# Stores between the weight loads of the last two projections, and another order for the last slab and the last LayerNorm

### Which function is being tuned?

```python
x1 = layer_norm(ALPHA * x + mix, ln1_g, ln1_b)
h, new_ffn = causal_dwconv(x1 @ w_up, s_ffn, fconv_w, fconv_b)      # w_up 2048 x 11008
hg, hv = jnp.split(h, 2, axis=-1)
x2 = layer_norm(ALPHA * x1 + (jax.nn.silu(hg) * hv) @ w_down, ln2_g, ln2_b)   # w_down 5504 x 2048

def layer_norm(x, g, b):
    mu = jnp.mean(x, axis=-1, keepdims=True)
    var = jnp.mean(jnp.square(x - mu), axis=-1, keepdims=True)
    return (x - mu) * lax.rsqrt(var + LN_EPS) * g + b
```

### What was edited?

Three parts. The stores of the states move from behind the last load to between the loads: the SSM states in 16 pieces of 256 KB, one behind each load from the third "up" slab on, then the convolution rows, and the pooling and FFN rows behind a load of the second "down" slab; the FFN rows of the prompt, before in 15 pieces, are one store. In the last "down" slab the k tiles 40, 41 and 42 no longer go to `acc`: `acc` is copied and turned behind k tile 39, and the weights of the last three are the standing operand of small matmuls that add straight into `turned`. The last LayerNorm takes its sums over channels by matmuls on the tiles themselves instead of VectorE's reductions, squares the mean on ScalarE, and splits the last scaling by ScalarE (tiles 0 to 6) and VectorE (7 to 15) instead of VectorE (0 to 8) and GpSimd (9 to 15).

```diff
+STATES_BEHIND = LOAD_OF[LAST["slab", SLAB_OF["up", 2]]]
+ROWS_BEHIND = STATES_BEHIND + 2 * G
+FFN_BEHIND = LOAD_OF[LAST["slab", SLAB_OF["down", 1]]]
...
+LAST_STAGES = (("dve", "last_square"), ("pe", "last_sums"), ("act", "last_mean_square"), ("dve", "last_variance"), ("act", "ln_std"), ("dve", "last_scale"), ("act", "last_affine"))
...
+LAST_DOWN = SLAB_OF["down", 3]
+DIRECT = JF - 3
+ACC_END = LAST["slab", LAST_DOWN] - 2
...
-            sp.wait_ge(st_read, G)
-            sp.dma_start(O["ssm_p"], ssm_out).then_inc(stored, 16)
-            sp.wait_ge(ty_ready, G)
-            sp.dma_start(O["ssm_s"], state).then_inc(stored, 16)
...
-            for rows, signal in zip(ROWS, rows_stored):
-                sp.dma_start(O["ffn_p"][rows], ffn_p[rows]).then_inc(signal, 16)
...
+                g, which = divmod(n - STATES_BEHIND, 2)
+                if 0 <= g < G and which == 0:
+                    sp.wait_ge(st_read, g + 1)
+                    sp.dma_start(O["ssm_p"][:, g], ssm_out[:, g]).then_inc(stored, 16)
+                elif 0 <= g < G:
+                    sp.wait_ge(ty_ready, g + 1)
+                    sp.dma_start(O["ssm_s"][:, g], state[:, g]).then_inc(stored, 16)
+                if n == ROWS_BEHIND:
+                    sp.wait_ge(rows_saved, len(SPLIT_SLABS))
+                    sp.wait_ge(c_conv, 2)
+                    sp.dma_start(O["conv_p"], conv_p).then_inc(stored, 16)
+                    sp.dma_start(O["conv_s"], conv_s).then_inc(stored, 16)
+                if n == FFN_BEHIND:
+                    sp.wait_ge(pool_saved, 1)
+                    sp.dma_start(O["pool"], pool_out).then_inc(stored, 16)
+                    sp.wait_ge(fconv, UP_SLABS)
+                    sp.dma_start(O["ffn_p"], ffn_p).then_inc(stored, 16)
+                    sp.dma_start(O["ffn_s"], ffn_s).then_inc(stored, 16)
...
+            def direct_slot(weights, first, k_tiles):
+
+                for j in range(min(STEP // WIDE, k_tiles - first)):
+                    for t in range(GT):
+                        for half in range(2):
+
+                            at = j * WIDE + t * P + HALF * half
+                            ins = pe.matmul(turn[HALF * half:HALF * (half + 1), t, 0:N], weights[:, at:at + HALF],
+                                            hidden[:, first + j], start=False,
+                                            stop=first + j == k_tiles - 1 and t == GT - 1)
                 ins.then_inc(used, 1)
...
+            def last_sum(out, total, tiles):
+                for h in range(0, P, HALF):
+                    pe.matmul(out[h:h + HALF], share[:, h:h + HALF], total, start=True, stop=False)
+
+                def add_tiles():
+                    for t in range(KT - 4, KT):
+                        for h in range(0, P, HALF):
+                            ins = pe.matmul(out[h:h + HALF], share[:, h:h + HALF], tiles[:, t], start=False, stop=t == KT - 1)
+                    return ins
+                return add_tiles
...
+            def last_affine(n):
+                c = C_LN + 2 * KT * n
+                act.wait_ge(last_scaled, 1)
+                for t in range(BY_ACT.start, BY_ACT.stop):
+                    ins = act.activation(res[:, t], res[:, t], ACT.Identity, bias=par[:, c + KT + t:c + KT + t + 1],
+                                         scale=par[:, c + t:c + t + 1])
+                ins.then_inc(last_act, 1)
...
+            def last_variance(n):
+                dve.wait_ge(last_mean, 1)
+                dve.tensor_copy(lnr[:, 6], last_m).then_inc(last_mean_out, 1)
+                dve.wait_ge(last_mean_out, 1)
+                last_centre(BY_ACT)
+                dve.wait_ge(last_mean_sq, 1)
+                dve.wait_ge(ln_sums_mm, n + 1)
+                dve.scalar_tensor_tensor(out=lnr[:, 9], in0=last_q, scalar=EPS, in1=lnr[:, 8], op0=ALU.add,
+                                         op1=ALU.subtract).then_inc(ln_var, 1)
+                last_centre(BY_DVE_LAST)
+
+            def last_scale(n):
+                dve.wait_ge(ln_sd, n + 1)
+                then(dve.reciprocal(lnr[:, 11], lnr[:, 10]))
+                x, tiles = res[:, BY_ACT], BY_ACT.stop - BY_ACT.start
+                dve.tensor_tensor(x, x, per_token(lnr[:, 11], tiles), ALU.mult).then_inc(last_scaled, 1)
+                x, tiles = res[:, BY_DVE_LAST], BY_DVE_LAST.stop - BY_DVE_LAST.start
+                then(dve.tensor_tensor(x, x, per_token(lnr[:, 11], tiles), ALU.mult))
+                then(dve.tensor_tensor(x, x, ln_columns(n, 0)[:, BY_DVE_LAST], ALU.mult))
+                dve.tensor_tensor(x, x, ln_columns(n, 1)[:, BY_DVE_LAST], ALU.add).then_inc(ln_dve, 1)
```

More of the change, by code:

```diff
@@ L310, with acc_end @@
                ("pool", "ln_scale"))
+LAST_STAGES = (("dve", "last_square"), ("pe", "last_sums"), ("act", "last_mean_square"), ("dve", "last_variance"), ("act", "ln_std"), ("dve", "last_scale"), ("act", "last_affine"))
 AFTER_NORM = dict(
     sum=1, ln_shift=0, ln_first_total=2, ln_first_mean=2, ln_first_centre=3, residual=6, ln_first_square=6,
-    ln_first_squares=7, ln_last=1, ln_sums=0, ln_variance=1, ln_std=2, ln_scale=1)
+    ln_first_squares=7, ln_last=1, ln_sums=0, ln_variance=1, ln_std=2, ln_scale=1,
+    last_square=1, last_sums=0, last_mean_square=1, last_variance=1, last_scale=2, last_affine=3)
+LAST_DOWN = SLAB_OF["down", 3]
+DIRECT = JF - 3
+ACC_END = LAST["slab", LAST_DOWN] - 2
+def acc_end(n):
+    return ACC_END if n == LAST_DOWN else LAST["slab", n]
 FULL_WIDTH = ("dt_turned", "dt_sums", "seg_first", "seg_second", "b_and_rows", "x_turned_first", "x_turned_second")
@@ L345, in plan @@
         e = LAST["slab", n]
+        done = acc_end(n)
         ahead = AHEAD if e < SPLIT_STEPS[-1] else 3
@@ L354, in plan @@
         else:
-            put("act", e + lag, "copy_slab", n)
-        put("pe", e + (0 if normed and i == 3 else lag), "turn_slab", n)
+            put("act", done + lag, "copy_slab", n)
+        put("pe", done + (0 if normed and i == 3 else lag), "turn_slab", n)
         if normed:
@@ L385, in plan @@
                     put(engine, e + AFTER_NORM[name], name, ln)
+        if kind == "down" and i == 1:
+            put("act", e, "last_table", 1)
         if kind == "down" and i == 0:
@@ L389, in plan @@
             ln = 0 if kind == "out" else 1
-            for engine, name in NORM_STAGES:
+            for engine, name in NORM_STAGES if ln == 0 else LAST_STAGES:
                 put(engine, e + AFTER_NORM[name], name, ln)
@@ L526, in bass_hybrid_layer @@
         ffn_s = sb("ffn_rows_s", [UP_SLABS, 4, HALO])
+        share = sb("channel_share", [P])
         place[0] = max(place[0], ssd_end)
@@ L535, in bass_hybrid_layer @@
         y_sums = ssd[:, 0:GT * Q].rearrange("p (t c) -> p t c", c=Q)
-        rows_stored = [sem(f"rows_stored{i}") for i in range(len(ROWS))]
         raw_in = [sem(f"raw_in{i}") for i in range(2 * (RING + SPARE))]
@@ L566, in bass_hybrid_layer @@
                              "ln_sd", "ln_rstd", "ln_dve", "ln_pool"))
+        last_mean, last_mean_out, last_mean_sq, last_scaled, last_act = (
+            sem(n) for n in ("last_mean", "last_mean_out", "last_mean_sq", "last_scaled", "last_act"))
         acc_clear, fold_ready, idle_clear = sem("acc_clear"), sem("fold_ready"), sem("idle_clear")
@@ L581, in bass_hybrid_layer @@
         X1_ORDER = ((slice(1, R), slice(0, Q)), (slice(0, 1), slice(Q, R)), (slice(R, N), slice(R, N)))
-        LN_ORDER = (X1_ORDER, ((slice(0, N), slice(0, N)),))
         LN_PARTS = (slice(0, 4), slice(4, 9), slice(9, KT))
         FIRST, LAST_TILES = slice(0, KT - 4), slice(KT - 4, KT)
+        BY_ACT, BY_DVE_LAST = slice(0, 7), slice(7, KT)
+        last_m, last_q = ssd[:, P:P + N], grp[0][:, 0:N]
         END = N_STEPS + 16
@@ L669, in _ @@
                     sp.dma_start(ffn_in, A["ffn_rows"]).then_inc(ffn_loaded, 16)
-            sp.wait_ge(st_read, G)
-            sp.dma_start(O["ssm_p"], ssm_out).then_inc(stored, 16)
-            sp.wait_ge(ty_ready, G)
-            sp.dma_start(O["ssm_s"], state).then_inc(stored, 16)
[L674 to L680, removed]
-            for rows, signal in zip(ROWS, rows_stored):
-                sp.dma_start(O["ffn_p"][rows], ffn_p[rows]).then_inc(signal, 16)
-            sp.dma_start(O["ffn_s"], ffn_s).then_inc(stored, 16)
-            sp.wait_ge(ln_dve, 4)
-            sp.wait_ge(ln_pool, 2)
+                g, which = divmod(n - STATES_BEHIND, 2)
[16 more added lines that the diff above has]
+                    sp.dma_start(O["ffn_s"], ffn_s).then_inc(stored, 16)
+            sp.wait_ge(ln_dve, 3)
+            sp.wait_ge(last_act, 1)
             sp.dma_start(O["y"], res).then_inc(stored, 16)
-            sp.wait_ge(stored, 7 * 16)
-            for signal in rows_stored:
-                sp.wait_ge(signal, 16)
+            sp.wait_ge(stored, (2 * G + 6) * 16)
         @block.tensor
@@ L737, in slab_slot @@
                     wait_clear(pe, n)
+                if n == LAST_DOWN and part * per_step >= DIRECT:
```

(67 more changed lines are left out.)

### What did one profiled run look like?

One profiled execution on the slowest core, in us unless ns is written; L12 is line 12 of the kernel. 1 busy time (PEld: TensorE's weight loads), 2 busy tenths in 40 slices (PEclk: granted clock), 3 DMA queues, 4 the chain that ended last, 5 costly groups with the idle time before them and its releaser, 6 DMA issues.

```text
span 1000.4 us, 13628 instructions; the slowest of 8 cores (997.3 to 1000.4 us)
## 1 busy us (share of the span) xinstructions
PE 845.2 (84%) x5638; PEld 445.2 (45%) x5638; DVE 294.0 (29%) x593; ACT 241.7 (24%) x378; POOL 285.2 (29%) x440
## 2 busy tenths in 40 slices
PE   7899999999999999999989765766677667759674
PEld 5667666666666666666653211221122122212111
DVE  3651545454544154545444130000000000000012
ACT  3233444344424253445331011000000000000000
POOL 1326252625352425252502011222222222300001
PEclk8999999999999999999999988899988999888798
DMA  8999999999999999999999999999999999999998
GB/s 269 333 342 332 330 341 341 334 336 331 343 334 334 344 335 338 338 338 340 330 323 343 335 338 351 337 344 343 340 343 332 340 347 337 344 343 341 338 339 307
DMA packets 35389, 335.84 MB, mean 336 GB/s; under 512 B 4032, under 2 KB 5120, under 8 KB 6400
## 3 DMA queue, kind: packets, MB, share of 16 engines
q1 hardware_dynamic: 35040, 333.92, 98.2%
q10 hardware_dynamic: 288, 1.06, 0.4%
HBM read 329.90 MB, written 5.06 MB: 335 GB/s over the span
## 4 chain that ended last, share of the span: by engine, by line
PE 59%; DMA 36%; DVE 3%; SPq 1%; issue 1%; ACT 0%; DVEq 0%; ACTq 0%
PE acc L742 30%; DMA w_more<-in_weights 26%; DMA w_raw<-in_weights 10%; PE grp L753 8%; PE grp L754 7%; PE grp L755 7%; PE turned L774 2%; PE ssd L861 1%; PE ssd L831 1%; PE ssd L851 1%; DVE x L1144 1%; PE ssd L798 0%; SPq L646 0%; DVE w_low L1058 0%; DVE dt_steps L1088 0%
## 5 line engine op out<-in xcount | busy, mean ns | idle before, releaser
L753 PE MATMUL grp<-x_pack,w_high 128*128 128x258 f32 x640 | 186.3, 291 | 0.0
L754 PE MATMUL grp<-x_pack,w_high 128*128 128x258 f32 x640 | 182.4, 285 | 0.0
L755 PE MATMUL grp<-x_pack,w_low 128*128 128x258 f32 x640 | 180.5, 282 | 0.0
L1387 POOL TENSOR_TENSOR w_low<-w_raw,w_high 128x384 fp32r<-128x384 f32 x81 | 108.8, 1351 | 232.4 <-ACT w_high L909 232.4
L742 PE MATMUL acc<-w_raw,x 128*36 128x512 f32 (+1 forms) x480 | 120.8, 651 | 50.7 <-DMA w_raw<-in_weights 46.5
L742 PE MATMUL acc<-w_raw,x_back 128*50 128x512 f32 x704 | 163.2, 598 | 0.0
L753 PEld LDWEIGHTS grp<-x_pack,w_high 128*128 128x128 f32 x640 | 120.8, 189 | 27.6 <-issue 24.6
L755 PEld LDWEIGHTS grp<-x_pack,w_low 128*128 128x128 f32 x640 | 122.6, 192 | 0.0
L754 PEld LDWEIGHTS grp<-x_pack,w_high 128*128 128x128 f32 x640 | 121.7, 190 | 0.0
L909 ACT ACTIVATE w_high<-w_raw 128x1024 fp32r<-128x1024 f32 x81 | 85.4, 1066 | 134.6 <-PE grp L755 86.8
L1058 DVE TENSOR_TENSOR w_low<-w_raw,w_high 128x640 fp32r<-128x640 f32 x81 | 75.1, 937 | 92.9 <-ACT w_high L909 92.1
(11 more groups left out here) (215 smaller groups left out, 787.2 us busy)
## 6 DMA issues: line engine op xcount, KB each, us to landing
w_raw<-in_weights SPq DMA_DIRECT2D x190, 1024.0 KB, 13.4
w_raw<-in_weights SPq DMA_DIRECT2D x15, 4096.0 KB, 28.3
w_more<-in_weights SPq DMA_DIRECT2D x10, 4096.0 KB, 27.9
w_raw<-in_weights SPq DMA_DIRECT2D x3, 2816.0 KB, 27.4
w_raw<-in_weights SPq DMA_DIRECT2D x3, 2048.0 KB, 22.3
w_more<-in_weights SPq DMA_DIRECT2D x2, 2048.0 KB, 24.9
state_s<-in_state SPq DMA_DIRECT2D x1, 2048.0 KB, 17.3
out_ssm_p<-state_p SPq DMA_DIRECT2D x1, 2048.0 KB, 32.7
```

The costliest lines, as they stand in the source:

```text
L753: pe.matmul(out, whi[:, SPLITS[s] % HIGHS, c], x_pack[:, k, 0, :], start=first, stop=False)
L754: pe.matmul(out, whi[:, SPLITS[s] % HIGHS, c], x_pack[:, k, 1, :], start=False, stop=False)
L755: ins = pe.matmul(out, wlo[:, place_of(s), c], x_pack[:, k, 0, :], start=False, stop=last)
L1387: pool.tensor_tensor(wlo[:, place_of(s), part], raw[:, place_of(s), part], whi[:, SPLITS[s] % HIGHS, part].bitcast(F32), ALU.subtract).the ...
```

### What were the times without the change?

| what | value |
|---|---|
| time, median of 3 runs | 999.56 us (998.17 to 999.65) |
| profiled execution, span of the slowest core | 1000.4 us (all cores 997.3 to 1000.4) |
| busy share | PE 84%, DVE 29%, ACT 24%, POOL 29% |
| moved by the core's 16 DMA engines | 335.84 MB, mean 336 GB/s; in all slices but the first (0.8) and the last (0.8) they are 0.9 busy or more |
| HBM read, written | 329.90 MB, 5.06 MB |
| the stores' sizes | SSM states 2048 KB twice, pooling rows 240 KB, FFN rows 88 KB twice, convolution rows 72 KB twice, y 288 KB |
| chain that ended last, by engine | PE 59%, DMA 36%, DVE 3% |

### What did the forecast say?

The prediction took the kernel as bound by its weight stream, with DMA engines always busy at 339 GB/s. 999.6 less 4.7 for the tail plus 1.7 for the stores gave 996.6 us, range 991.5 to 1004.

### Faster or slower?

The edit cost 2.1% of the run time.

The changed kernel takes 1020.39 us (1018.24 to 1022.83, 4 runs) against 999.42 us before. The ratio is 1.0211, with a 95% interval of 1.0191 to 1.0230: slower by 21 us, far outside the predicted range of 991.5 to 1004. Some executions on this chip are slower by some per cent, with the cores of one half at a lower clock: every ratio here leaves these out, while a time is the median of all executions, so a ratio can differ by up to 0.001 from that of the two times.

A forecast was written before the change was run, and what follows sets the result against it.

The forecast's parts named there:

- a shorter tail: After the last weights land: last matmuls, copy, turn and LayerNorm together 4.7 us less.
- the price of a store among loads: Some 4.8 MB of stores ahead of the last load: mostly hidden in 82 GB/s of room, costing 1.7 us.
- the bound: About 358 GB/s for a core when both cores of an HBM domain stream; the loads' 339 agrees with it.
- The rival that the prediction named: Engines strictly in order: 4.8 MB at 421 GB/s delay the last load up to 11 us; 1002 us; chance of slower 0.29.
- The direct k tiles: Last three k tiles straight into the turned bank: 24 small matmuls, about 1.0 us, copy and turn over earlier; 2.3 us less.
- LayerNorm: Last LayerNorm: about 0.9 us less up to the square root, about 1.5 less from there to the end.
- The store of y: Final store of the output y: stays at 3.1 us.

### Why was the prediction wrong?

The prediction forecast 996.6 us: 4.7 us less from a shorter tail, 1.7 us more from the stores. The kernel takes 1020.4.

**The main cause.** Before the change the DMA engines are busy all the time up to the landing of the last weight load (share 0.99 to 1.00), and everything behind waits for that load. The stores of the states, 4.2 MB, were issued behind it, and ran for the most part while the last matmuls and LayerNorm did. There they are free: with these stores left out the kernel before takes 1.0004 of its time (0.9994 to 1.0014). Between the loads they push every later load back. With the stores alone moved the kernel takes 1018.6 us (ratio 1.0186), and the changed kernel without the states' stores 999.3 us (ratio 1.0014) instead of 1020.4. The last load lands 16 us later (984.9 to 1001.1 us, mean of the cores; 981.1 to 999.5 in a pair of traces from one chip, with the stores at the end and with them moved). The engines are idle at the end: on the slowest core their share is 0.18 from 1000 to 1005 us, and 0.01 behind that. The Trainium skill ("DMA: Bandwidth & Descriptors", Queues, rings and completion order) says that each DMA engine takes up what its ring holds in order. The traces agree: a 256 KB store among the loads lands 31 to 33 us after its issue (medians), as the 4 MB loads around it do with 30 us.

**The step that failed: the price of a store among loads.** The prediction read 421 GB/s in a window where loads and stores ran together, 339 with loads alone, and took the difference of 82 GB/s for room in which stores would hide. That window stood at the very end, where the last and shortest loads ran and half of the bytes were already stores (1.0 of 2.1 MB). In "up", with one store of 256 KB behind each load of 4 MB, the engines moved 332 GB/s (338 with the stores alone moved), no more than the 340 of loads alone (344 in the trace from the same chip as the 338). There was no room at all. 4.2 MB at 340 GB/s would be 12.3 us; by the end of "up" the changed kernel was 15.5 us late, as the loads beside the stores also took 1 to 4% longer by core (packets of 32 KB 1554 to 1587 ns, before 1529 to 1536). The pair from one chip shows the two parts, in 15.8 us: the stores' own 2048 packets of 84 ns are 10.8 us of 16 engines' time, and the rest, some 5 us, fits loads that took 1550 to 1562 ns instead of 1513 to 1526. The Trainium skill ("HBM Reference", Specifications) gives a core about 358 GB/s when both cores of an HBM domain stream. Loads at 340 fit below it, and so do loads and stores together at 332 to 338 in "up". The 421 GB/s of the last window are above it: there the figure doesn't hold for the mix, and the measurement decides. The prediction named the bound, but not what it makes of stores among loads. The traces don't show which part of the chip is the limit.

**Neither size nor direction.** One store of 2 MB for eight of 256 KB made no difference (ratio 1.0197 against 1.0186). Loads of the same bytes in place of the stores made it worse (1.0257). What counts is that something stands ahead of a load that the end waits for.

**The rival that the prediction named.** It said that engines working in order would push the last load back by up to 11 us, and put 7 us into its time of 1002. That was the right mechanism, with a price too low twice: it took the 421 GB/s of the end for the rate, and only half to two thirds of the result, without a reason. The measured 16 us allow no such discount for the 4.8 MB of all stores (14 us at 340 GB/s). Some of them had moved ahead of the last landing before the change too (1.2 MB of the states, mean of the cores), but they had held no load up that can be measured: from the end of "up" to the last landing it was 114.8 us with them, and 114.0 with the states' stores left out. That they ran on engines which had done their part of the loads is likely, but only argued.

**The direct k tiles: 2.3 us forecast, nothing measured.** From the last landing to the add of the last slab it is 3.6 us, before 3.5. The trace writes each of these float32 matmuls as two records. Sixteen records in 0.68 us were eight matmuls and not sixteen (the program turns a slab by two matmuls for each of its four tiles), so 24 direct ones are 48 records and take 1.41 us at full clock, 1.61 on the slowest core, where 1.0 was forecast. And copy (0.74 us) and turn (0.73 us) aren't over when the last weights land: on the slowest core the last k tiles were there before TensorE had done the 32 records of the tiles ahead (8.60 us at a granted clock of 0.81), so copy, turn and direct matmuls all follow one another. On the other seven cores too the last weights had landed when the copy began, to 0.1 us.

**LayerNorm: 2.4 us forecast, 1.3 measured** (7.0 to 5.7 us from the add to the issue of y). On the slowest cores 0.6 us of it fell up to the square root (2.6 to 2.0 us), where 0.9 was forecast, and 0.7 behind it (4.3 to 3.6 us up to the issue of y), where 1.5 was. ScalarE's seven operations on 36 columns take 2.26 us, 0.32 us for each, and end last; VectorE is through its nine tiles 0.8 us sooner.

**The store of y: no change forecast, 1.0 us less measured** (3.5 to 2.5 us from its issue to the end), as no stores are ahead of it.

**Why even the good parts bring nothing alone.** With the new last slab and LayerNorm and the stores back at the end, the kernel takes 998.9 us (ratio 1.0004, 0.9995 to 1.0014). LayerNorm is 1.4 us shorter there (5.6 us), but the other stores aren't done: y takes 5.2 us from issue to end where it took 3.5 before. The end is set by compute and stores together.

**Open.** Why stores and loads at the end move at 421 GB/s, and in "up" don't, wasn't settled. Nor was why the changed kernel, with 2.3 us less in its tail, isn't faster than the kernel with only the stores moved (ratios 1.0211 and 1.0186, intervals 1.0191 to 1.0230 and 1.0169 to 1.0203, from different sets of runs). Its loads beside the stores were a little slower (1554 to 1587 ns for 32 KB against 1550 to 1562), and its granted clock was lower on one half of the chip (0.90 to 0.91 over the whole run). Nor is it known what put the engines out of step ahead of the last landing: in its last 20 us they were idle for 3.1 us in the changed kernel (mean of the cores), 2.7 without the states' stores, but only 0.7 in the kernel before without them.

### What carries over to other kernels?

When the DMA engines are full up to the last load and compute follows it, that last stretch is the place where stores can be free, as the 4.2 MB were here: put them behind the last load, and price each byte that is moved ahead of it at the loads' own rate or dearer (here 16 to 18 us for 4.8 MB, 14 at the loads' rate). A rate read where the traffic changes its kind is no evidence of room elsewhere; look for room in a window with the mix that the change will make. And before shortening the compute behind the last load, see whether the stores beside it would let the end come sooner.

### What did the runs show of the hardware?

- Stores of 16 KB rows took 641 to 682 ns a packet (means of the cores) at the end of the kernel before, but 741 to 1001 ns among the loads in "up" (the states as one store each). Stores in 2 KB rows took 84 ns a packet among loads, the rate of 390 GB/s on 16 engines (16 x 2048 B / 84 ns). The 32 KB load packets beside them took longer: 1550 to 1562 ns, against 1540 to 1549 beside the whole stores and 1513 to 1526 with all stores at the end (one chip). The total was the same.
- Loads of 2 KB rows took 154 to 179 ns a packet in the same place (means of the cores), twice as long as stores of the same rows. That is a tail: 72 to 79% of them took 84 ns, one in ten over 370 ns, and the slowest about 1 us.
- The 16 engines aren't all busy up to the last landing when loads alone are left. With all stores moved up they were idle for 3.1 to 3.8 us of the last 20 us ahead of the last landing (means of the cores, in two kernels); with the stores at the end they were never idle there, and 2.6 to 3.0 us of that time went to the stores of the states.
